# A hybrid decoder layer on one core: the first projection in three passes of upper and lower parts

### What is the reference?

```python
def token_mixer(h, S0, lb, w_in, w_out, hgrn_norm_g, gmlp_ln_g, gmlp_ln_b, gmlp_w_s, gmlp_b_s):
    p = h @ w_in                                   # 1024 x 3072
    q, f, i, g, u, v = jnp.split(p, [...], axis=-1)
    fg = lb + (1.0 - lb) * jax.nn.sigmoid(f)
    o, S_fin = hgrn2_recurrence(heads(silu(q)), heads(1.0 - fg), heads(i), heads(jnp.log(fg)), S0)
    o = o * lax.rsqrt(jnp.mean(o * o, axis=-1, keepdims=True) + EPS) * hgrn_norm_g
    o_a = o * jax.nn.silu(g)
    ug, vf = gelu(u), gelu(v)
    vn = layer_norm(vf) * gmlp_ln_g + gmlp_ln_b
    o_b = gmlp_spatial(ug, vn, gmlp_w_s, gmlp_b_s)
    return jnp.concatenate([o_a, o_b], axis=-1) @ w_out, S_fin, vn

def memory_kv(mem, norm_mem_g, w_xk, w_xv):
    mn = rms_norm(mem, norm_mem_g)
    return mn @ w_xk, mn @ w_xv

def decoder_layer(x, mem_k, mem_v, S0, ...):
    y, S_fin, vn = token_mixer(rms_norm(x, norm_mix_g), S0, lb, ...)
    x = x + y
    x = x + cross_attention(rms_norm(x, norm_x_g), mem_k, mem_v, w_xq, w_xo)
    x = x + moe_ffn(rms_norm(x, norm_ffn_g), w_router, b_router, w1, b1, w2, b2)
    return x, S_fin, vn
```

### What does the change do?

Units 1 to 11 of the first projection, so chunks 2 to 23, are multiplied in three passes of upper and lower parts; unit 0 stays in float32. The normed input gets an upper and a lower part on VectorE (`hT_upper`, `hT_lower`), each unit an upper part on ScalarE (`upper_in`) and a lower part on VectorE (`lower_in`), in the fixed order of those engines. The units of `w_in` are loaded into four slots in place of six; the other two slots and a third place hold the upper parts in turn. The memory's sum of squares moves from GpSimd to VectorE; the memory norm and the first normalization of the gMLP values move behind the last lower part, and the load of the old state moves behind the sum over the memory's squares. In the diff, pieces that only moved or gave room are cut.

```diff
@@ -52,8 +52,11 @@
 U_IN, U_XK, U_XV, U_OUT, U_XQ, U_KC, U_VC, U_XO = 0, 12, 16, 20, 24, 28, 36, 44
 PRE_UNITS = 48
-SPLIT_UNITS = [u + i for u in (U_XV, U_OUT, U_XQ, U_XO) for i in range(4)]
+IN_SPLIT = 11
+SPLIT_UNITS = list(range(1, 1 + IN_SPLIT)) + [u + i for u in (U_XV, U_OUT, U_XQ, U_XO) for i in range(4)]
 LATE_SLOT = [14, 15, 11, 12, 13, 4, 5, 8] + [2, 0, 1, 9, 10, 3, 6, 7] + [14, 15, 4, 5]
+IN_LOADS = 4
+IN_LAST = [8, 9, 10, 11, 10, 11]
 UPPER_SLOT = [10, 6, 7] * 4 + [2, 0, 1, 2]
...
         pf, pq, pg, pu, pi, pv = (Z.take(H * T, H, T) for _ in range(6))
-        vtok = Z.take(TT * 512, TT, 512)
-        Z.at += 8 * 256
-        ktok = Z.take(TT * 512, TT, 512)
+        vtok, vtok_s = Z.take(2 * 512, 2, 512), Z.take(P)
+        assert Z.at == IN_LOWER
+        Z.at += KT * T + P
+        ktok, ktok_s = Z.take(2 * 512, 2, 512), Z.take(P)
+        Z.at += 512 - P
...
-        rstd_m = pu[:, 0, 0:MEM]
+        rstd_m = std[:, 0:MEM]
...
+        in_uppers = [slot_r[IN_LOADS], slot_r[IN_LOADS + 1], places_r[xT_at + KT * T][:, 0:SLOT]]
+        w_upper = [in_uppers[i % 3] for i in range(IN_SPLIT)] + [slot_r[s] for s in UPPER_SLOT]
         oT_upper, oT_lower = split_tile(8 * SLOT), split_tile(xT_at + KT * T)
         xo_upper = split_tile(M0 + 6144)
+        hT_upper, hT_lower = split_tile(M0 + 1792), in_lower[:, :].rearrange("p (k t) -> p k t", k=KT)
...
-        sq = [cells(g_at, g_at + KT * T).rearrange("p (k t) -> p k t", k=KT), m(0, KT * MEM, KT, MEM),
+        sq = [cells(g_at, g_at + KT * T).rearrange("p (k t) -> p k t", k=KT), m(9472, KT * MEM, KT, MEM),
...
         def unit_slot(u):
-            return u % PRE if u < U_KC else LATE_SLOT[u - U_KC]
+            return u % IN_LOADS if u < U_XK else u % PRE if u < U_KC else LATE_SLOT[u - U_KC]
...
             for u in range(U_KC):
-                if u >= PRE:
+                if IN_LOADS <= u < U_XK:
+                    wait_unit_used(sp, u - IN_LOADS)
+                elif U_XK <= u < U_XK + PRE:
+                    wait_unit_used(sp, IN_LAST[u - U_XK])
+                elif u >= U_XK + PRE:
                     wait_unit_used(sp, u - PRE)
...
-            def add_squares(i):
-                pool.wait_ge(sq_done, i + 2)
-                for n in (4, 2):
-                    link(pool.tensor_tensor(sq[i][:, 0:n, :], sq[i][:, 0:n, :], sq[i][:, n:2 * n, :], ALU.add))
-                pool.tensor_tensor(sq[i][:, 0, :], sq[i][:, 0, :], sq[i][:, 1, :], ALU.add).then_inc(sq_sum, 1)
...
-            pool.dma_start(st_f.rearrange("p (b v) -> p b v", v=P), s0.rearrange("n k v -> k n v")).then_inc(st_in, 16)
...
-            add_squares(1)
+            pool.wait_ge(ss_done, 2)
+            pool.dma_start(st_f.rearrange("p (b v) -> p b v", v=P), s0.rearrange("n k v -> k n v")).then_inc(st_in, 16)
...
+            def make_upper(i):
+                u = SPLIT_UNITS[i]
+                act_e.wait_ge(ring_in[unit_slot(u)], 16 * unit_fill(u))
+                a.copy(w_upper[i], slot[unit_slot(u)]).then_inc(w_upper_done, 1)
+            def upper_in(u):
+                if u == 3:
+                    act_e.wait_ge(x_split, 2)
+                if u >= 3:
+                    act_e.wait_ge(proj, 2 * (u - 3) + 2)
+                make_upper(u - 1)
+            def upper_unit(i):
+                if i >= 3:
+                    act_e.wait_ge(proj, 32 + 2 * (i - 2))
+                make_upper(IN_SPLIT + i)
...
+            def through(dst, fn, first, heads=range(H)):
+                for h in heads:
...
+            upper_in(1)
+            root(0, T)
+            upper_in(2)
+            upper_in(3)
+            through(pf, ACT.Sigmoid, 0)
+            upper_in(4)
+            act_e.wait_ge(mem_in, 16)
+            squares(1, memT)
+            act_e.wait_ge(fg_done, H)
+            a.activation(ex[0], pf, ACT.Ln).then_inc(ln_done, 1)
+            upper_in(5)
+            upper_in(6)
+            act_e.wait_ge(consts, 2)
             token_rows(vtok, vtok_s, 0)
-            root(1, MEM)
+            act_e.wait_ge(scan_done, H)
+            a.activation(dec_p, bsum[:, :, CH - 1:SEQ:CH], ACT.Exp).then_inc(ex_done, 1)
+            a.activation(dec_s, bsum[:, :, SEQ + DECL - 1:T:DECL], ACT.Exp).then_inc(ex_done, 1)
+            act_e.wait_ge(ex_in, 1)
+            a.activation(ex[0], ex[0], ACT.Exp).then_inc(ex_done, 1)
             a.activation(ex[1], bsum, ACT.Exp).then_inc(ex_done, 1)
+            upper_in(7)
+            upper_in(8)
             for tt in range(TT):
                 act_e.wait_ge(tok_ps, TT + tt + 1)
                 a.activation(vn[0:ROWS[tt], tt, :], ps[4 + tt][0:ROWS[tt], :], ACT.Gelu_apprx_tanh).then_inc(tok_done, 1)
-            through(pq, ACT.Silu, 12)
+            through(pq, ACT.Silu, 12, range(2))
+            upper_in(9)
+            through(pq, ACT.Silu, 12, range(2, H))
+            root(1, MEM)
             act_e.wait_ge(ex_in, 2)
             a.activation(ex[1], bsum, ACT.Exp).then_inc(ex_done, 1)
             a.activation(ex[0], bsum, ACT.Exp, scale=-1.0).then_inc(ex_done, 1)
             act_e.wait_ge(bn_done, 1)
             a.activation(lrs, mv[:, :, 1], ACT.Sqrt, bias=eps).then_inc(bn_std, 1)
             token_rows(ktok, ktok_s, 2 * TT)
-            through(pg, ACT.Silu, 16)
+            upper_in(10)
+            through(pg, ACT.Silu, 16, range(2))
+            upper_in(11)
+            through(pg, ACT.Silu, 16, range(2, H))
             for k in range(2):
                 act_e.wait_ge(o_ps, k + 1)
@@ -652,14 +689,6 @@
             act_e.wait_ge(vn_done, TT)
             a.dma_start(gv_s, vn[0:TS, 2, :]).then_inc(gv_out, 16)
...
             for c in range(KT):
                 act_e.wait_ge(proj, 24 + c + 1)
                 a.copy(kT[:, c, :], ps[c % 3][:, 0:MEM]).then_inc(evac_a, 1)
@@ -869,6 +898,29 @@
             link(v.reciprocal(lsum, lsum))
             link(v.tensor_tensor(lb, lbt[:, 0, :], lsum, ALU.mult))
             link(v.tensor_scalar(omlb, lb, -1.0, 1.0, ALU.mult, ALU.add))
+            def upper(dst, src):
+                return v.tensor_copy(dst, src)
+            def make_lower(i):
+                u = SPLIT_UNITS[i]
+                dve.wait_ge(w_upper_done, i + 1)
+                v.tensor_tensor(slot_r[unit_slot(u)], slot[unit_slot(u)], w_upper[i], ALU.subtract).then_inc(w_split, 1)
+            def lower_in(u):
+                make_lower(u - 1)
+            def lower_part(i):
+                make_lower(IN_SPLIT + i)
+            dve.wait_ge(h_done, KT)
+            upper(hT_upper, hT).then_inc(x_split, 1)
+            dve.wait_ge(x_split, 1)
+            v.tensor_tensor(hT_lower, hT, hT_upper, ALU.subtract).then_inc(x_split, 1)
+            lower_in(1)
             dve.wait_ge(std_done, 1)
             link(v.reciprocal(rstd, std))
@@ -886,51 +938,60 @@
                         t3[:, :, SEQ:T].rearrange("p h (b t) -> p h b t", b=DECB))
             (bp, bs), (ep, es) = parts(bsum), parts(ex[0])
-            evac(0, 1, 2, 3)
+            evac(0, 1)
+            lower_in(2)
+            evac(2, 3)
+            lower_in(3)
             for h in range(H):
                 dve.wait_ge(evac_a, h + 1)
                 v.tensor_scalar(pf[:, h, :], pf[:, h, :], omlb[:, h:h + 1], lb[:, h:h + 1],
                                 ALU.mult, ALU.add).then_inc(fg_done, 1)
             evac(4, 5)
+            lower_in(4)
+            evac(6)
+            lower_in(5)
+            evac(7)
             dve.wait_ge(ln_done, 1)
             dve.wait_ge(consts, 1)
             for h in range(H):
+                if h == 2:
+                    evac(8)
                 v.tensor_tensor_scan(bsum[:, h, :], reset, ex[0][:, h, :], 0.0, ALU.mult, ALU.add).then_inc(scan_done, 1)
-            evac(6)
+            lower_in(6)
+            evac(9)
             link(v.tensor_scalar(pf, pf, -1.0, 1.0, ALU.mult, ALU.add))
             dve.wait_ge(scan_done, H)
             v.tensor_tensor(ep, bp[:, :, :, CH - 1:CH].to_broadcast([P, H, NCH, CH]), bp, ALU.subtract)
             v.tensor_tensor(es, bs[:, :, :, DECL - 1:DECL].to_broadcast([P, H, DECB, DECL]), bs,
                             ALU.subtract).then_inc(ex_in, 1)
-            evac(7, 8)
-            evac(9)
+            evac(10)
+            lower_in(7)
+            dve.wait_ge(sq_done, 3)
+            link(v.tensor_tensor(sq[1][:, 0:4, :], sq[1][:, 0:4, :], sq[1][:, 4:8, :], ALU.add))
+            link(v.tensor_tensor(sq[1][:, 0:2, :], sq[1][:, 0:2, :], sq[1][:, 2:4, :], ALU.add))
+            v.tensor_tensor(sq[1][:, 0, :], sq[1][:, 0, :], sq[1][:, 1, :], ALU.add).then_inc(sq_sum, 1)
+            evac(11)
             dve.wait_ge(ex_done, 3)
             v.tensor_tensor(k2, pf, ex[0], ALU.mult).then_inc(k2_done, 1)
-            evac(10)
-            dve.wait_ge(std_done, 2)
-            link(v.reciprocal(rstd_m, std[:, 0:MEM]))
-            for k in range(KT):
-                if k == 4:
-                    evac(11)
```

(88 more changed lines are left out.)

### What did one profiled run look like?

How to read it: one execution, slowest core, us unless ns; L and a number is a source line. 1 busy time by engine, 2 the same in 40 slices (tenths; PEclk the granted TensorE clock), 3 DMA queues, 4 the chain that set the end, 5 groups by cost and what they waited for, 6 DMA issues and landing times.

```text
span 1240.7 us, 16218 instructions
## 1 busy us (share of the span) xinstructions
PE 1160.5 (94%) x6549; PEld 577.8 (47%) x6549; DVE 387.7 (31%) x729; ACT 232.3 (19%) x405; POOL 62.9 (5%) x102
## 2 busy tenths in 40 slices
PE   7999999997999999999998989898989898989996
PEld 5778899887434344343333333332323232323332
DVE  3555768377221222212121213131121212121214
ACT  3342244144101111010111011110101110111012
POOL 5302001123000000000000000000000000000000
PEclk9999999997999999999999999999999999999999
DMA  9833399996899999999999999999999999999994
GB/s 312 258 129 102 113 327 340 360 346 263 327 428 428 427 428 429 428 428 429 428 428 429 429 427 428 429 428 428 429 428 428 429 429 428 428 429 428 428 428 169
DMA packets 79748, 466.52 MB, mean 376 GB/s; under 512 B 4384, under 2 KB 51008, under 8 KB 54912
## 3 DMA queue, kind: packets, MB, share of 16 engines
q1 hardware_dynamic: 72816, 455.36, 89.7%
q0 software_dynamic: 1504, 6.13, 1.5%
q10 hardware_dynamic: 5392, 4.54, 1.2%
HBM read 460.32 MB, written 5.70 MB: 376 GB/s over the span
## 4 chain that ended last, share of the span: by engine, by line
PE 65%; DMA 30%; DVE 2%; ACT 1%; issue 1%; SPq 0%; ACTq 0%; DVEq 0%
DMA ring<-w 30%; PE bank L1739 21%; PE bank L1774 12%; PE bank L1356 9%; PE bank L1526 5%; PE bank L1714 5%; PE bank L1694 4%; PE bank L1514 2%; PE bank L1758 1%; ACT rest L801 1%; PE bank L1695 1%; PE bank L1586 1%; DMA ring<-w_in 1%; PE bank L1611 1%; PE bank L1557 1%; PE bank L1570 1%
## 5 line engine op out<-in xcount | busy, mean ns | idle before, releaser
L1739 PE MATMUL bank<-ring,rest 128*64 128x512 f32 x2048 | 457.8, 595 | 38.1 <-DMA ring<-w 31.7
L1739 PEld LDWEIGHTS bank<-ring,rest 128*64 128x64 f32 x2048 | 142.7, 136 | 333.0 <-issue 256.0
L1774 PE MATMUL bank<-ring,rest 128*64 128x512 f32 x1024 | 226.8, 595 | 17.0 <-ACT rest L801 17.0
L1281 DVE TENSOR_SCALAR rest<-bank 128x512 f32<-128x512 f32 x32 | 22.1, 692 | 486.9 <-PE bank L1739 486.9
L1774 PEld LDWEIGHTS bank<-ring,rest 128*64 128x64 f32 x1024 | 71.3, 137 | 151.2 <-issue 134.9
L1260 DVE TENSOR_TENSOR rest<-rest,bank 128x512 f32<-128x512 f32 (+1 forms) x102 | 66.9, 680 | 227.8 <-PE bank L1714 227.7
L1356 PE MATMUL bank<-rest,ring 128*128 128x288 f32 (+1 forms) x512 | 125.4, 405 | 8.5 <-DMA ring<-w_in 8.5
L797 ACT ACTIVATE rest<-rest 128x512 f32<-128x512 f32 x32 | 20.2, 630 | 523.4 <-DVE rest L1281 523.4
L1356 PEld LDWEIGHTS bank<-rest,ring 128*128 128x128 f32 x512 | 97.6, 192 | 33.9 <-DMA ring<-w_in 8.5
L1714 PE MATMUL bank<-rest 128*128 128x512 f32 (+1 forms) x204 | 98.4, 611 | 1.3 <-ACT rest L809 1.3
L809 ACT COPY rest<-bank 64x512 f32<-64x512 f32 x64 | 37.1, 580 | 225.2 <-PE bank L1774 224.5
(11 more groups left out here) (292 smaller groups left out, 712.8 us busy)
## 6 DMA issues: line engine op xcount, KB each, us to landing
ring<-w SPq DMA_DIRECT2D x192, 2048.0 KB, 33.5
ring<-w_in SPq DMA_DIRECT2D x12, 1024.0 KB, 12.0
ring<-k_t SPq DMA_DIRECT2D x8, 1024.0 KB, 12.3
ring<-v_c SPq DMA_DIRECT2D x8, 1024.0 KB, 7.2
ring<-w_xk SPq DMA_DIRECT2D x4, 1024.0 KB, 4.9
ring<-w_xv SPq DMA_DIRECT2D x4, 1024.0 KB, 4.9
ring<-w_out SPq DMA_DIRECT2D x4, 1024.0 KB, 7.6
ring<-w_xq SPq DMA_DIRECT2D x4, 1024.0 KB, 12.6
```

The costliest lines, as they stand in the source:

```text
L1739: last = t.matmul(out, slots[:, k, :], w[:, col], start=False, stop=(k == KT - 1))
L1774: last = t.matmul(ps[2][CAP * ds:CAP * ds + CAP, :], actT[:, at:at + CAP], w[:, b, 512 * ds:512 * ds + 512], start=(a == 0 and b == 0), st ...
```

### How long did it take before?

| what | value |
|---|---|
| time, median of 3 runs | 1242.89 us (1242.62 to 1244.21) |
| profiled execution | 1242.38 us, its span 1240.7 us |
| granted TensorE clock, mean | 0.993 |
| TensorE matmul busy | 1160.5 us (94%) |
| VectorE busy | 387.7 us (31%) |
| ScalarE busy | 232.3 us (19%) |
| GpSimd busy | 62.9 us (5%) |
| loads and stores | 466.52 MB, mean 376 GB/s |
| chain that ended last | PE 65%, DMA 30%, DVE 2%, ACT 1% |

### Faster or slower?

The kernel needs nearly the same time, 0.4% less.

The changed kernel takes 1238.35 us (median of 7 runs, 1236.69 to 1240.65) against 1243.18 us of the kernel before, measured beside it: a ratio of 0.996, 95% interval 0.9949 to 0.9972. That is 4.8 us faster, not the 10.5 us forecast. The profiled execution took 1238.85 us with a span of 1237.0 us.

The account below looks back on a forecast made before the run. TensorE was taken to bound the kernel where the change acts (31 to 90 us). The gain of 15.4 us less 5 us of losses was put at 10.5 us net, fully passed on: 1232.4 us, range 1227.5 to 1238.5.

Parts of the forecast that it names:

- Gross gain: First projection: 22 of 24 chunks go from float32 (3.88 us) to three passes (3.18 us), 15.4 us less.
- Passed on in full: After the front, the expert stage: time taken off the front reaches the end in full, net 10.5 us.
- At the start: Chunk 2, after 20 us, waits for the input's parts and the first unit's lower part: 1.5 to 2 us off.
- In the middle: First projection stage: VectorE about 85% busy in a fixed order, holds in the main with short waits: about 1 us off.
- At the end: Ahead of the key projection VectorE is packed; the state update waits for expanded values behind the moved norm: about 2 us.
- The rival named for the other side: VectorE paces the stage, each lower part 1 to 1.5 us late: about 1246 us; chance of slower by over 0.2%: 0.04.

Follow-up runs that it names:

- both losses taken away: Changed kernel with GpSimd's four multiplies started behind the expanded values and VectorE's three sums behind the evacuation of chunk 11: 1229.9 us, ratio 0.989.

### Why the forecast had the right side and the wrong size

**The main cause of the small gain.** The change moves the memory norm and the gMLP normalization on VectorE to just behind chunk 21 of the 24 of the first projection, and that is where GpSimd multiplies the old state by its decay, four instructions of 2 us. They hold VectorE up: the memory norm (products of two tensors) took 4.90 us in place of 3.3 and the gMLP normalization 7.68 us in place of 3.2, 6.2 us in all. The expanded values (the sample tokens' values spread out by sample, which the state update reads) are made on VectorE behind them, and came so late that TensorE stood still for 4.1 us ahead of the first state update, and then worked at half clock, which cost 1.7 us more over four key chunks. With the multiplies cut to one column each the norms took 3.26 and 3.16 us, the wait and the half clock were gone, and the kernel took 1232.3 us in place of 1238.4 to 1239.0. With the multiplies kept and only started behind the expanded values it took 1232.7 us. The Trainium skill ("SBUF — State Buffer", section "SBUF: two separate sides") says that VectorE and GpSimd share one pair of ports: a GpSimd instruction, or a VectorE instruction in a two-port mode or (against one of GpSimd that reads SBUF) with two inputs in SBUF, holds it for its whole length when it starts first, and the other waits. The traces agree: products of two tensors of 0.46 and 0.52 us came out at 2.03 and 1.97 us beside GpSimd, and one-input scalings of 0.34 us at up to 1.94. A reciprocal beside GpSimd stayed at 1.93 us. Which mode the scalings ran in no trace shows; that GpSimd's multiplies are what held them is shown by the runs without and with the multiplies moved.

**Gross gain, right.** The forecast took 3.88 us for a float32 chunk and 3.18 us for one in three passes, so 22 x 0.70 = 15.4 us. The chunks of the first projection ran at 3.17 to 3.18 us (9.52 us for three), and with both losses taken away the kernel was 14.1 us faster than before (1229.9 us against 1243.97), which leaves 1.3 us; 1.1 us of waits for VectorE that the kernel before does not have are in that profile (0.6, 0.3 and 0.2).

**Passed on in full, right.** In the first profile TensorE was 4.1 us earlier at the value projection, 3.85 us at the output projection and 3.7 us at the end of the profiled spans.

**At the start, right in size in the first profile, for another reason.** 1.5 to 2 us were taken off because chunk 2 would wait for the input's parts and the first lower part. In the first profile it did not wait: the lower part was ready at 19.7 us, while chunk 1 ran to 20.7. What was lost there is 1.2 us in chunk 0, which took 5.6 to 7.2 us over seven profiles with the change and 5.9 in the one before, and 0.2 us in the first load. Where chunk 0 took 5.6 us, TensorE did wait for the first lower part, by 0.6 us; the wait that the forecast meant is worth at most that in these profiles.

**In the middle, mis-sized: about 1 us forecast, 2.2 us of wait and up to 1.5 us of half clock measured.** The forecast reckoned VectorE about 85% busy in the stage and took that to do, with short waits. It was busy 41.6 of the 59 us from 31 to 90 us, 71%, and TensorE waited all the same: the share is an average, and the order inside it mattered: the three sums of the memory's squares, 2.3 us that had been GpSimd's, stood ahead of the evacuation of chunk 11, which the value transposes needed. With the sums put behind that evacuation the wait was 0.3 us and the kernel took 1235.2 us. The forecast counted neither the sums nor the clock behind a wait.

**At the end, mis-sized: 2 us forecast, 5.8 us measured.** This is the step that failed most. The place was right, the state update waiting for the expanded values behind the moved norms. The size, about 2 us, was given without a sum, and GpSimd's multiplies beside the norms, which cost VectorE 6.2 us, and the clock behind the wait, 1.7 us, were put at nothing. That the norms take 3.3 and 3.2 us held only where GpSimd did no work. With the multiplies cut there was no wait at all: the expanded values were ready at 111.4 us, 2.1 us before the state update began at 113.5. Making the expanded values ahead of the norms did not help (1238.8 us): VectorE was behind all the same and TensorE waited 3.5 us at the second state update. So it was the lost time on VectorE, not the place of one operation.

**The rival named for the other side**, every lower part arriving late, did not happen: in the first profile TensorE waited twice for VectorE inside the stage, for an evacuation and for the expanded values, and never for a lower part of the first projection. With both losses taken away it waited once for one, 0.6 us for the first.

The ledger of the first profile closes. 15.4 us of gain, less 1.5 at the start, 2.2 + 1.5 at the transposes and 0.3 in the chunk behind them, leave 9.9 us, which is where TensorE stood ahead of the state update (115.27 against 125.18 us); less 4.1 and 1.7 it is 4.1 us.

### What carries over to other kernels?

When work is moved on VectorE, look at what GpSimd does in the place where it lands: here the durations that products of two tensors and short scalings had with GpSimd idle did not hold beside its multiplies of tensors in SBUF, and that of a reciprocal did. Here one wait on GpSimd's side, so that it meets operations with room behind them, was worth 5.6 to 6.3 us. And price a wait of TensorE with the clock behind it: 4.1 us of standing still cost 5.8.

### What was not expected of the hardware?

- GpSimd's multiplies of 2.0 us held single VectorE instructions of 0.34 to 0.52 us up to about their own length (at most 2122 ns), while reciprocals of 1.93 us beside them were untouched. GpSimd lost little by it: its four took 7.9 to 8.4 us in every place that was tried.
- Which VectorE instructions stand beside the multiplies sets the price: 6.2 us against the norms as they stood, 6.6 us with all of it in the memory norm (9.82 us against 3.26), 3.0 us against the output norms with their reciprocals, 1.2 us in the kernel before (2.40 us against 1.21).
- A wait of 4.1 us was followed by half clock in all three profiles of kernels that had it, worth 1.7 us each time: twice it came behind the state update and fell on the four key chunks (15.70 us in place of 14.01), once on the state update already (2.09 in place of 1.07, and 14.64 for the chunks). Behind the wait of 2.2 to 2.4 us at the transposes they took 2.82 us in three of five profiles and 1.53 us in two, and the length of the wait does not tell them apart (2.2, 2.2 and 2.3 us; 2.3 and 2.4 us).
